# The first stage of a two-layer encoder kernel in another order on all five engines

**Profile.** One profiled execution on the slowest core, in us unless ns is written; L12 is line 12 of the kernel. 1 busy time (PEld: TensorE's weight loads), 2 busy tenths in 40 slices (PEclk: granted clock), 3 DMA queues, 4 the chain that ended last, 5 costly groups with the idle time before them and its releaser, 6 DMA issues.

```text
span 370.3 us, 6787 instructions; the slowest of 8 cores (366.9 to 370.3 us)
## 1 busy us (share of the span) xinstructions
PE 351.4 (95%) x2462; PEld 329.6 (89%) x2462; DVE 239.9 (65%) x645; ACT 228.3 (62%) x454; POOL 157.8 (43%) x128
## 2 busy tenths in 40 slices
PE   6599999999999999999999999999999999989992
PEld 5599988899999999999888999999988888979881
DVE  1888867756385556434453963745598798787865
ACT  2568994854476545343444646454887587998952
POOL 0002646500545718250005305660643529787990
PEclk9699999999999999999999999999999999998998
DMA  7999830615433054204140480043757628995301
GB/s 166 323 304 327 274 112 2 168 64 96 160 114 115 6 153 137 50 2 145 35 163 10 112 243 8 12 148 67 252 190 270 186 71 317 294 343 140 122 12 58
DMA packets 19985, 53.42 MB, mean 144 GB/s; under 512 B 5472, under 2 KB 7520, under 8 KB 19952
## 3 DMA queue, kind: packets, MB, share of 16 engines
q1 hardware_dynamic: 19808, 52.96, 46.1%
q10 hardware_dynamic: 144, 0.03, 0.0%
HBM read 51.64 MB, written 0.56 MB: 141 GB/s over the span
## 4 chain that ended last, share of the span: by engine, by line
PE 83%; ACT 5%; DVE 4%; DMA 2%; issue 2%; POOL 1%; SPq 0%; DVEq 0%; ACTq 0%
PE J L724 59%; PE PV L1127 6%; PE T L1026 6%; PE S L1105 6%; DMA xt<-in_xt 2%; PE S L724 2%; PE T L724 2%; ACT W L630 2%; POOL W L635 1%; PE PV L1141 1%; ACT WR L630 1%; DVE L L1179 1%; PE PV L724 1%; PE PV L1398 1%; ACT LP L1407 1%
## 5 line engine op out<-in xcount | busy, mean ns | idle before, releaser
L635 POOL TENSOR_TENSOR W<-WRAW,W 128x1024 fp32r<-128x1024 f32 x45 | 108.1, 2422 | 139.0 <-ACT W L630 138.6
L724 PE MATMUL J<-W,hT 128*128 128x256 f32 x792 | 103.9, 287 | 0.9 <-DVE W L635 0.8
L724 PE MATMUL J<-hT,W 128*128 128x512 f32 (+2 forms) x576 | 101.1, 331 | 0.0
L724 PEld LDWEIGHTS J<-W,hT 128*128 128x128 f32 x792 | 98.3, 193 | 1.7 <-DVE W L635 1.0
L724 PEld LDWEIGHTS J<-hT,W 128*128 128x128 f32 x576 | 88.3, 189 | 7.2
L630 ACT ACTIVATE W<-WRAW 128x1024 fp32r<-128x1024 f32 x48 | 49.3, 1053 | 2.5 <-DMA WRAW<-in_w_in 2.3
L1031 ACT ACTIVATE PT<-T 128x512 fp32r<-128x512 f32 (+2 forms) x56 | 24.6, 485 | 22.3 <-PE T L1026 18.8
L1147 ACT ACTIVATE L<-L,negm 128x640 f32<-128x640 f32 (+2 forms) x24 | 23.3, 971 | 20.5 <-DVE negm L1179 20.4
L1035 DVE TENSOR_TENSOR PT<-T,PT 128x512 fp32r<-128x512 f32 (+2 forms) x56 | 28.6, 546 | 3.1 <-ACT PT L1031 2.8
L635 POOL TENSOR_TENSOR WR<-WRRAW,WR 128x1024 fp32r<-128x1024 f32 x11 | 26.1, 2393 | 9.6 <-ACT WR L630 9.6
L1105 PE MATMUL S<-KX,QX 128*128 128x512 f32 (+2 forms) x96 | 23.6, 353 | 0.0
(11 more groups left out here) (197 smaller groups left out, 575.7 us busy)
## 6 DMA issues: line engine op xcount, KB each, us to landing
WRAW<-in_w_in SPq DMA_DIRECT2D x48, 512.0 KB, 5.8
WRRAW<-in_w_out SPq DMA_DIRECT2D x16, 512.0 KB, 6.9
xt<-in_xt SPq DMA_DIRECT2D x8, 512.0 KB, 12.4
XN<-in_x_rows SPq DMA_DIRECT2D x8, 512.0 KB, 11.6
BIAS_B<-cum_forget SPq DMA_DIRECT2D x8, 512.0 KB, 6.3
HK<-in_ext_bias SPq DMA_DIRECT2D x8, 192.0 KB, 3.5
WVFRAW<-in_w_first SPq DMA_DIRECT2D x4, 264.0 KB, 10.4
X<-in_x_rows SPq DMA_DIRECT2D x2, 512.0 KB, 5.0
```

Of the source, the lines that this page charges most:

```text
L635: eng.tensor_tensor(parts[LO], raw, parts[HI].bitcast(F32), ALU.subtract)\
L724: mm = nc.tensor.matmul(bank_of(gr)[:, 0:width(gr)], lhsT, rhs, start=(m == 0), stop=(m == per - 1))
```

**Timings so far.**

- time, median of 3 runs: 374.72 us (374.08 to 375.33)
- profiled execution, its own time: 372.05 us
- its span, slowest core (all cores): 370.3 us (366.9 to 370.3)
- PE, PEld busy: 351.4 us (95%), 329.6 us (89%)
- DVE, ACT, POOL busy: 65%, 62%, 43%
- mean granted TensorE clock of the core: 0.981

**Reference program.**

```python
def layer_ab(x, norm_g, w_in, rel_bias, f_bias, w_out):
    h = rms_norm(x, norm_g)                      # x (1, 1024, 1024) float32
    proj = h @ w_in                              # 1024 x 4104
    qa, ka, va, qb, kb, vb, f_logit, gate = split_cols(proj, ...)
    log_f = jax.nn.log_sigmoid(f_logit + f_bias)
    ya = chunked_relbias_attention(qa, ka, va, rel_bias)
    yb = forgetting_attention(qb, kb, vb, log_f)  # needs the running sum of log_f
    y = concatenate([ya, yb]) * jax.nn.silu(gate)
    return x + y @ w_out
# then layer_c (sliding window, rotary, sinks) and a last rms_norm
```

**Change tried.** The order lists of the five engines are changed in the first stage; no instruction is added or taken away. The first weights' quarters are loaded and split ahead of most x tiles, the :a halves of the first two groups run ahead of their :b halves, the natural rows are loaded behind x tiles 0 to 5, and `load.1` (query weights), `square` (the constants with the identity), `pack`, `roots` and `load.3`/`load.4` change places. From `V.1.7` on the lists are as before.

```diff
@@ TENSOR_ORDER
-idle V.0.6:a V.0.6:b V.0.7:a V.0.7:b V.0.0:a V.0.0:b V.0.1:a V.0.1:b V.0.2:a V.0.2:b V.0.3:a V.0.3:b V.0.4:a V.0.4:b
-V.0.5:a V.0.5:b Q.0.0:a Q.0.0:b roots.0 Q.0.1:a Q.0.1:b roots.1 roots.2 K.0.0:a K.0.0:b K.0.1:a K.0.1:b cumulate
+idle V.0.6:a V.0.7:a V.0.6:b V.0.7:b V.0.0:a V.0.0:b V.0.1:a V.0.1:b V.0.2:a V.0.2:b V.0.3:a V.0.3:b V.0.4:a V.0.4:b
+V.0.5:a V.0.5:b roots.0 Q.0.0:a Q.0.0:b Q.0.1:a Q.0.1:b roots.1 K.0.0:a K.0.0:b K.0.1:a roots.2 cumulate K.0.1:b
@@ SCALAR_ORDER
-first.hi.0 first.split.0 first.split.1 first.split.2 first.split.3 first.hi.1 first.hi.2 first.hi.3 first.square.0
-first.square.1 first.root.0 first.hi.4 first.hi.5 first.root.1 first.hi.6 first.square.2 first.hi.7 first.square.3
-V.0.6 V.0.7 hi.1.0 first.root.2 first.square.4 hi.1.1 first.square.5 V.0.0 first.root.3 round.0 first.square.6
-first.square.7 first.root.4 hi.2.0 roots.0 V.0.1 V.0.2 V.0.3 V.0.4 hi.2.1 round.1 V.0.5 Q.0.0 exps logs Q.0.1 roots.1
-roots.2 hi.3.1 hi.3.0 K.0.0 K.0.1 K.0.2 hi.4.0 hi.4.1 K.0.3 G.0.0 ...
+first.split.0 first.split.1 first.hi.0 first.hi.1 first.split.2 first.split.3 first.hi.2 first.hi.3 first.hi.4
+first.square.0 first.hi.5 first.hi.6 hi.1.0 first.root.0 first.hi.7 first.square.1 first.square.2 hi.1.1
+first.square.3 first.root.1 first.root.2 round.0 V.0.6 first.square.4 V.0.7 V.0.0 first.square.5 first.square.6
+first.root.3 first.square.7 first.root.4 hi.2.0 V.0.1 roots.0 V.0.2 V.0.3 hi.2.1 V.0.4 V.0.5 Q.0.0 Q.0.1 round.1 exps
+logs hi.3.0 roots.1 hi.3.1 K.0.0 roots.2 K.0.1 hi.4.1 hi.4.0 K.0.2 K.0.3 G.0.0 ...
@@ VECTOR_ORDER
-first.weigh.0 first.weigh.1 first.lo.0 first.split.0 first.weigh.2 first.split.1 first.split.2 first.split.3
-first.lo.1 first.weigh.3 first.lo.2 first.lo.3 first.weigh.4 first.stats.0 first.weigh.5 first.lo.4 first.lo.5 negate
-first.weigh.6 first.weigh.7 first.lo.6 first.stats.1 halves first.lo.7 V.0.6 first.stats.2 V.0.7 V.0.0 first.stats.3
-first.stats.4 prepare.Q.0.0 V.0.1 V.0.2 V.0.3 prepare.Q.0.1 V.0.4 V.0.5 forget Q.0.0 Q.0.1 prepare.K.0.0 logs
-prepare.K.0.1 K.0.0 cumulate scan prepare.K.0.2 K.0.1 K.0.2 ...
+first.split.0 first.weigh.0 first.split.1 first.lo.0 first.weigh.1 first.lo.1 first.split.2 first.split.3
+first.weigh.2 first.weigh.3 first.lo.2 first.weigh.4 first.lo.3 first.lo.4 first.weigh.5 first.weigh.6 first.lo.5
+first.weigh.7 first.lo.6 first.lo.7 first.stats.0 first.stats.1 first.stats.2 V.0.6 V.0.7 negate V.0.0 first.stats.3
+first.stats.4 halves V.0.1 V.0.2 prepare.Q.0.0 V.0.3 prepare.Q.0.1 V.0.4 V.0.5 Q.0.0 forget Q.0.1 logs cumulate
+prepare.K.0.0 K.0.0 scan prepare.K.0.1 prepare.K.0.2 K.0.1 K.0.2 ...
@@ GPSIMD_ORDER
-zeros lo.1.0 lo.1.1 lo.2.0 fold lo.2.1 ones lo.3.0 pack lo.3.1 lo.4.0 ...
+pack fold lo.1.0 lo.1.1 zeros lo.2.0 lo.2.1 ones lo.3.0 lo.3.1 lo.4.0 ...
@@ SYNC_ORDER
-x.0 x.1 first.0 x.2 first.1 first.2 first.3 x.3 rows.0 rows.1 x.4 x.5 x.6 x.7 rows.2 rows.3 rows.4 load.1 rows.5
-rows.6 square rows.7 load.2 load.3 pads load.4 sums bias.0.0 ...
+first.0 x.0 first.1 x.1 first.2 first.3 x.2 x.3 x.4 x.5 rows.0 x.6 load.1 x.7 rows.1 rows.2 rows.3 rows.4 square
+rows.5 rows.6 rows.7 load.2 load.4 load.3 pads sums bias.0.0 ...
```

More of the change, by code:

```diff
@@ L187 @@
 SCALAR_ORDER = """
-first.hi.0 first.split.0 first.split.1 first.split.2 first.split.3 first.hi.1 first.hi.2 first.hi.3 first.square.0
-first.square.1 first.root.0 first.hi.4 first.hi.5 first.root.1 first.hi.6 first.square.2 first.hi.7 first.square.3
-V.0.6 V.0.7 hi.1.0 first.root.2 first.square.4 hi.1.1 first.square.5 V.0.0 first.root.3 round.0 first.square.6
-first.square.7 first.root.4 hi.2.0 roots.0 V.0.1 V.0.2 V.0.3 V.0.4 hi.2.1 round.1 V.0.5 Q.0.0 exps logs Q.0.1 roots.1
-roots.2 hi.3.1 hi.3.0 K.0.0 K.0.1 K.0.2 hi.4.0 hi.4.1 K.0.3 G.0.0 V.1.7 V.1.4 exp.0.0 probs.0.0 exp.0.1 G.0.1 exp.0.2
@@ L193 @@
[L193 to L202, removed]
@@ L203 @@
-rot.4 probs1.0 hi.28.1 hi.29.0 exp1.2 hi.30.0 probs1.1 exp1.3 probs1.2 hi.29.1 G1.2.1 probs1.3 rot.5 exp1.4 hi.30.1
-hi.31.0 hi.31.1 exp1.5 probs1.4 y1.0123 G1.3.1 probs1.5 exp1.6 exp1.7 hi.32.1 hi.32.0 probs1.6 probs1.7 y1.45 y1.67
-last
+first.split.0 first.split.1 first.hi.0 first.hi.1 first.split.2 first.split.3 first.hi.2 first.hi.3 first.hi.4
+first.square.0 first.hi.5 first.hi.6 hi.1.0 first.root.0 first.hi.7 first.square.1 first.square.2 hi.1.1
+first.square.3 first.root.1 first.root.2 round.0 V.0.6 first.square.4 V.0.7 V.0.0 first.square.5 first.square.6
@@ new lines @@
+first.root.3 first.square.7 first.root.4 hi.2.0 V.0.1 roots.0 V.0.2 V.0.3 hi.2.1 V.0.4 V.0.5 Q.0.0 Q.0.1 round.1 exps
+logs hi.3.0 roots.1 hi.3.1 K.0.0 roots.2 K.0.1 hi.4.1 hi.4.0 K.0.2 K.0.3 G.0.0 V.1.7 V.1.4 exp.0.0 probs.0.0 exp.0.1
+G.0.1 exp.0.2 hi.5.1 probs.0.1 V.1.2 V.1.6 hi.5.0 V.1.5 probs.0.2 exp.0.3 V.1.3 probs.0.3 hi.6.0 hi.7.0 exp.0.4 hi.6.1
+hi.7.1 Q.1.0 probs.0.4 exp.0.5 Q.1.1 K.1.2 hi.8.0 probs.0.5 hi.8.1 K.1.0 K.1.1 exp.1.0 K.1.3 hi.9.0 probs.1.0 exp.1.1
+G.1.1 V.2.7 hi.9.1 G.1.0 V.2.4 probs.1.1 exp.1.2 hi.10.0 V.2.1 V.2.2 probs.1.2 V.2.3 exp.1.3 exp.1.4 hi.10.1 probs.1.3
@@ new lines @@
+V.2.5 V.2.0 V.2.6 exp.1.5 probs.1.4 Q.2.1 K.2.0 Q.2.0 probs.1.5 K.2.1 hi.11.1 hi.11.0 exp.2.0 hi.12.1 hi.12.0 K.2.2
+K.2.3 exp.2.1 probs.2.0 exp.2.2 G.2.1 probs.2.1 V.3.6 exp.2.3 hi.13.0 probs.2.2 G.2.0 V.3.4 hi.13.1 hi.14.1 exp.2.4
+probs.2.3 V.3.5 V.3.2 hi.14.0 V.3.3 probs.2.4 V.3.7 hi.15.0 Q.3.0 exp.2.5 hi.15.1 probs.2.5 K.3.0 K.3.1 Q.3.1 exp.3.0
+K.3.3 hi.16.0 hi.16.1 K.3.2 probs.3.0 hi.17.0 hi.17.1 exp.3.1 y.1.01 y.0.4567 y.1.4567 y.0.01 G.3.0 hi.18.0 hi.18.1
+G.3.1 exp.3.2 probs.3.1 exp.3.3 probs.3.2 hi.19.0 hi.20.0 probs.3.3 exp.3.4 hi.19.1 hi.20.1 y.1.23 probs.3.4 exp.3.5
@@ L206 @@
+hi.21.0 hi.21.1 square.1 norm1.1 rms.1 probs.3.5 hi.22.0 KV.0.1 hi.22.1 hi.23.0 y.0.23 hi.23.1 rot.0 hi.24.0 hi.24.1
+rot.1 hi.25.0 G1.0.1 norm1.0 square.0 rms.0 hi.25.1 hi.26.0 KV.0.0 hi.26.1 hi.27.0 rot.3 rot.2 G1.1.1 hi.28.0 hi.27.1
+exp1.0 exp1.1 rot.4 probs1.0 hi.28.1 hi.29.0 exp1.2 hi.30.0 probs1.1 exp1.3 probs1.2 hi.29.1 G1.2.1 probs1.3 rot.5
+exp1.4 hi.30.1 hi.31.0 hi.31.1 exp1.5 probs1.4 y1.0123 G1.3.1 probs1.5 exp1.6 exp1.7 hi.32.1 hi.32.0 probs1.6 probs1.7
+y1.45 y1.67 last
 """
 VECTOR_ORDER = """
-first.weigh.0 first.weigh.1 first.lo.0 first.split.0 first.weigh.2 first.split.1 first.split.2 first.split.3
@@ L211 @@
-first.lo.1 first.weigh.3 first.lo.2 first.lo.3 first.weigh.4 first.stats.0 first.weigh.5 first.lo.4 first.lo.5 negate
-first.weigh.6 first.weigh.7 first.lo.6 first.stats.1 halves first.lo.7 V.0.6 first.stats.2 V.0.7 V.0.0 first.stats.3
-first.stats.4 prepare.Q.0.0 V.0.1 V.0.2 V.0.3 prepare.Q.0.1 V.0.4 V.0.5 forget Q.0.0 Q.0.1 prepare.K.0.0 logs
-prepare.K.0.1 K.0.0 cumulate scan prepare.K.0.2 K.0.1 K.0.2 prepare.K.0.3 prepare.G.0.0 K.0.3 G.0.0 rows.0.0 V.1.7
-rows.0.1 probs.0.0 rows.0.2 V.1.4 G.0.1 added.0.0 gated.0.0 probs.0.1 V.1.2 rows.0.3 added.0.1 gated.0.1 probs.0.2
@@ L216 @@
-added.0.2 V.1.6 rows.0.4 probs.0.3 V.1.5 gated.0.2 rows.0.5 V.1.3 prepare.Q.1.0 prepare.Q.1.1 added.0.3 probs.0.4
-Q.1.0 gated.0.3 Q.1.1 prepare.K.1.2 prepare.K.1.0 K.1.2 added.0.4 gated.0.4 prepare.K.1.1 probs.0.5 K.1.0 K.1.1
-rows.1.0 prepare.K.1.3 added.0.5 rows.1.1 K.1.3 probs.1.0 gated.0.5 added.1.0 rows.1.2 G.1.1 V.2.7 prepare.G.1.0
+first.split.0 first.weigh.0 first.split.1 first.lo.0 first.weigh.1 first.lo.1 first.split.2 first.split.3
+first.weigh.2 first.weigh.3 first.lo.2 first.weigh.4 first.lo.3 first.lo.4 first.weigh.5 first.weigh.6 first.lo.5
@@ new lines @@
+first.weigh.7 first.lo.6 first.lo.7 first.stats.0 first.stats.1 first.stats.2 V.0.6 V.0.7 negate V.0.0 first.stats.3
+first.stats.4 halves V.0.1 V.0.2 prepare.Q.0.0 V.0.3 prepare.Q.0.1 V.0.4 V.0.5 Q.0.0 forget Q.0.1 logs cumulate
+prepare.K.0.0 K.0.0 scan prepare.K.0.1 prepare.K.0.2 K.0.1 K.0.2 prepare.K.0.3 prepare.G.0.0 K.0.3 G.0.0 rows.0.0
+V.1.7 rows.0.1 probs.0.0 rows.0.2 V.1.4 G.0.1 added.0.0 gated.0.0 probs.0.1 V.1.2 rows.0.3 added.0.1 gated.0.1
+probs.0.2 added.0.2 V.1.6 rows.0.4 probs.0.3 V.1.5 gated.0.2 rows.0.5 V.1.3 prepare.Q.1.0 prepare.Q.1.1 added.0.3
@@ L219 @@
+probs.0.4 Q.1.0 gated.0.3 Q.1.1 prepare.K.1.2 prepare.K.1.0 K.1.2 added.0.4 gated.0.4 prepare.K.1.1 probs.0.5 K.1.0
+K.1.1 rows.1.0 prepare.K.1.3 added.0.5 rows.1.1 K.1.3 probs.1.0 gated.0.5 added.1.0 rows.1.2 G.1.1 V.2.7 prepare.G.1.0
 gated.1.0 G.1.0 V.2.4 probs.1.1 added.1.1 rows.1.3 V.2.1 probs.1.2 V.2.2 rows.1.4 gated.1.1 rows.1.5 added.1.2 V.2.3
@@ L238 @@
 GPSIMD_ORDER = """
-zeros lo.1.0 lo.1.1 lo.2.0 fold lo.2.1 ones lo.3.0 pack lo.3.1 lo.4.0 lo.4.1 lo.5.0 lo.5.1 lo.6.0 lo.6.1 lo.7.0 lo.7.1
+pack fold lo.1.0 lo.1.1 zeros lo.2.0 lo.2.1 ones lo.3.0 lo.3.1 lo.4.0 lo.4.1 lo.5.0 lo.5.1 lo.6.0 lo.6.1 lo.7.0 lo.7.1
 lo.8.0 lo.8.1 bias.1.0 bias.1.1 bias.1.2 lo.9.0 lo.9.1 bias.1.3 bias.1.4 bias.1.5 lo.10.0 lo.10.1 lo.11.0 lo.11.1
@@ L248 @@
 SYNC_ORDER = """
-x.0 x.1 first.0 x.2 first.1 first.2 first.3 x.3 rows.0 rows.1 x.4 x.5 x.6 x.7 rows.2 rows.3 rows.4 load.1 rows.5
```

(3 more changed lines are left out.)

**Effect.** The edit cost 1.6% of the run time.

| | kernel before | changed kernel |
|---|---|---|
| time, median of 4 runs | 374.56 us (374.08 to 375.33) | 380.65 us (379.62 to 381.57) |
| ratio | | 1.016, 95% interval 1.0126 to 1.0194 |
| profiled execution, its span | 372.05, 370.3 us | 381.57, 379.4 us |
| spans by core | 366.9 to 370.3 us | 373.6 to 379.4 us |

The account below looks back on a forecast made before the run. Where the change acts, the kernel was taken as bound by when TensorE can start. 1.6 us won over the first three groups, less 0.3 at the first key group, gave 1.3 us won: 373.4 us, range 371.8 to 375.2.

Parts of the forecast that it names:

- should carry the shift to the end: Rest of the kernel, after the first stage's start: keeps its order and carries the gain through; sum 1.3 us won.
- The start: First three value groups: first product near 12.3 us, 1.3 us earlier; groups end near 23.4 instead of 25.0, 1.6 us won.
- a stall of 0.7 us ahead of the third group: Third group: VectorE must first do two more weight quarters, four weighings and three low parts, until 20.3 us.
- The 0.8 us of slack at the first key group: Low weights written until 45.55, used at 46.36; up to 0.8 us of gain could be given back, 0.3 taken off.
- The strongest way to slower: Root rows ahead of the first query group stall TensorE by 3 us: 376.4 us; slower by over 0.3% had chance 0.17.
- The named cause: For the root-row stall: natural rows come behind all x, evacuations wait for their roots, identity's transfer sits ahead on ScalarE.

**Why the prediction was wrong.**

The changed kernel took 380.65 us beside 374.56, where 373.4 us in a range of 371.8 to 375.2 was forecast. The step that failed is that the rest of the kernel "should carry the shift to the end": the sum had no term for a wait at the root rows, the small products that spread the roots for the query group. In its place the runs showed such a wait on every core, 3.13 us on the slowest one, with 2.2 us more on the products behind it.

**Main cause.** In the changed order GpSimd does a small addition, which needs the identity matrix, ahead of the two low parts of the query weights. It therefore idled 20.6 us, and ran both low parts (4.7 us) from 34.8 us on, on top of VectorE's third chain for the roots of the mean squares. Two operations of the chain took 2.33 and 1.98 us instead of 0.15 to 0.17. ScalarE and VectorE work their lists in order, so the evacuations and the later squares stood behind it, and TensorE waited at the first root rows: 1.4 to 5.1 us over the cores, 4.6 to 6.0 us when the kernel ran on another chip. Behind such a wait its clock was 0.50, which is 1.2 GHz, and its 48 query products took up to 8.3 us instead of 5.6. With that addition moved behind the low parts and nothing else, the median core span fell from 375.4 to 370.4 and 370.5 us in two runs; the kernel before has 368.2 to 368.3. That is some 5 of the 7.2 us of loss per core. These medians come from different chips, tied by the equal kernel before. The whole kernel's times of that variant, 373.17 and 376.48 us beside 371.5, are single ones.

The Trainium skill, in SBUF — State Buffer, section Who interferes with whom, says that VectorE and GpSimd share one pair of ports as an exclusive lock, and that `tensor_scalar` can take it, the later of the two then blocking fully. The trace agrees for the first blocked operation, which ends as GpSimd's does (34.90 + 2.33 = 37.23, and the first of GpSimd's two, half of 4.70 from 34.82, ends at 37.17). The second ends at 39.94, 0.4 us behind GpSimd's second low part.

**The start: right in mechanism, near in size.** The forecast put the first product at 12.3 us, a stall of 0.7 us ahead of the third group, and the third group's end at 23.4. Measured on the slowest core: 11.28, 0.69 and 22.85, with one more stall, of 1.51 us ahead of the second group's first half, that was not named. But this core overstates the gain. The forecast had read the slowest core of one execution of the kernel before, where the first product came at 13.57; on four other cores of that same execution it came at 10.2 to 10.5, and at 9.8 to 11.3 in the changed kernel. In the mean of the eight cores the third group ended at 22.6 us instead of 23.5, 0.9 us won where 1.6 were forecast. And the shift would not have reached the end even without the wait: with the start alone put into the kernel before, the ratio was 1.0018 (0.9981 to 1.0054). Part of it was waited away at later root rows (0.6 to 1.1 us on three cores). How the remainder is lost was not settled.

**The 0.8 us of slack at the first key group** was not what counted: the group began 5.2 us later, and TensorE did not wait for its weights.

**The strongest way to slower was the right place and was priced too low.** The forecast named a stall of 3 us at the root rows that were moved ahead of the first query group, with 376.4 us, and gave all slower outcomes 0.17. The stall was 3.13 us. It left out that the clock falls in such a gap (2.2 us more on the query products), and it did not ask where GpSimd's work would land when the small addition was moved, though the trace of before has the same collision in small, an operation of 1.53 us where 0.17 is usual:

```profile
34.98 4.75 POOL L635 TENSOR_TENSOR W<-WRAW,W 128x1024 fp32r<-128x1024 f32 x2 [16.65 <-ACT W L630]
...
35.88 1.53 DVE L1008 TENSOR_SCALAR nt<-nt 128x2 f32<-128x2 f32 x1
```

With the stall as measured and the fall of the clock behind it, 376.4 us becomes 378.7; the last 1.9 us to the measured time are not put down to anything in particular, and the clock below is a candidate. The named cause, late rows and root rows too early in TensorE's list, is not the main one either. With the root rows moved back alone the kernel was still 1.3% over the kernel before, with 2.1 to 4.1 us of wait at the first query group; with two evacuations moved forward as well, 1.6% over it on a chip where the changed kernel was 2.1% over it, with up to 3.6 us of wait one stage later.

**The clock at 0.81.** On the chip of the result all eight cores were granted 0.81 from about 24 us to between 38 and 42 us. On the slowest core the last five value groups (120 products) took 16.25 us there instead of 14.66. That stretch alone cost little, since TensorE only came later to the same wait: it was done with these groups at 37.5 to 39.7 us, and its root rows began at 40.7 to 43.5; on a chip without the 0.81 it was done at 36.3 to 38.1, and they began at 41.6 to 42.8. The later stretches at 0.81 have no wait to hide in. Of the 32 core spans of the changed kernel's four executions, the five with a mean clock of 0.974 or more have a median of 373.5 us and the others 376.9, beside 368.9 in the profile of the kernel before, so they are probably part of the loss there. They are not the main cause: on another chip no core of the changed kernel's profile showed 0.81, and it was 2.1% over the kernel before. What brings it was not found. It came on cores that had been at 0.50 from 12 to 18 us as on those that had not, and neither 28 idle products at the start nor the faster start alone brought it on the chip where they ran. The Trainium skill, in TensorE: Matmul & The Clock Gate, section Seeing it yourself, describes a peak-current limiter that takes a whole die to 13/16 of the clock, 1.95 GHz, in all-core matmul work. The value agrees with 0.81; that it should hold throughout such a kernel does not, since the kernel before ran on the same chip at 1.00 through that stretch.

**Left open.** With the addition moved behind the low parts, 2.1 and 2.3 us per core remain over the kernel before. The collision was not gone there, it had moved: the first low part of the query weights now ran from about 28 us on beside VectorE's work on the last x tiles. On six of eight cores two of VectorE's operations took 4.57 us together instead of 2.44; on the other two a single one took 3.07 and 3.46 us instead of 1.22, and these two cores waited longest at the root rows, 2.6 and 2.1 us. That this is all that remains is not shown, since in no run GpSimd's work was clear of VectorE's. Late loads of the natural rows were the guess; with the query weights loaded behind the rows the core span stayed at 370.4 us, but the low parts then blocked an operation of the root chain (1.95 us) and one right behind it (1.53 us), so that run does not acquit them.

**What to carry to other kernels.**

When an order is changed on several engines, follow each engine's list to where its long operations will run now, also on the idle engine: one small operation that waits for a late transfer turned 20 us of free time into 4.7 us on top of a chain of tiny operations. Look again after the repair: with that operation moved, GpSimd's work cost VectorE about 2 us at another place. Before moving the consumer that waits, find what is late; moving the waiters only moved the wait by one stage, twice. And take a start-up gain from all cores, since the slowest core of one execution shows a start that others do not have.

**What the hardware showed.**

- Which operations of VectorE a GpSimd `tensor_tensor` blocks depends on their kind and shape: `tensor_scalar` on 128x1 took 0.15 us in the middle of one (33.36 within 32.66 to 35.06), on 128x2 or 128x8 it took 1.53 to 2.33 us when it began inside one, and a reciprocal on 128x2 took 0.17 us (37.27, with GpSimd busy from 34.82 to 39.52). Two `tensor_tensor` on 128x1024 took 4.57 us instead of 2.44.
- A wait of 2.6 us ahead of the query groups cost one core another 2.8 us, its 48 products taking 8.33 us instead of 5.58 at a clock of 0.50, while cores that waited 0 to 2.1 us in the same execution kept full speed. In another run one core waited 2.7 us and kept it, and one waited 2.5 us and lost it, so length alone doesn't decide.
- The same two kernels differ by 1.6% on one chip and by 2.1% on another.
